# Head and rest of the activations in one 512-column matmul, summed by VectorE from a pair of banks

### Which function is being tuned?

```python
def swiglu(h, w_gate_up, w_down):
    gate, up = jnp.split(h @ w_gate_up, 2, axis=-1)
    return (jax.nn.silu(gate) * up) @ w_down

# first_block, for layer in range(2):
#   x = x + rms_norm(mixer(rms_norm(x, mix_pre_g[layer])), mix_post_g[layer])
#   x = x + rms_norm(swiglu(rms_norm(x, ffn_pre_g[layer]), w_gate_up[layer], w_down[layer]), ffn_post_g[layer])
```

### What does the change do?

The activations' head and rest become two halves of one tensor `XT`, and PSUM is allocated as four pairs of banks. In the two feed-forward parts of the first block, one matmul of 512 columns takes the head and the rest of the activations through a weight head; the weight rest adds to the 256 columns of the head alone. Each of the two feature tiles of a piece has a bank of its pair, with the head's sums in one half and the rest's in the other. VectorE adds the halves by a reduction, for the gate into `SG` (where ScalarE's Silu now works in place) and for the up part into `MT`, and multiplies there. The eviction of the last modulation piece moves one step ahead.

```diff
-        XTH = fixed("XTH", [P, 8, T], F32R)
-        XTL = fixed("XTL", [P, 8, T], F32R)
+        XT = fixed("XT", [P, 2, 8, T], F32R)
+        XTH, XTL = XT[:, 0, :, :], XT[:, 1, :, :]
...
+        PP = [ctx.enter_context(nc.psum_tensor(f"ps{i}", [P, 2, 512], F32)) for i in range(4)]
+        PS = [PP[i // 2][:, i % 2, :] for i in range(8)]
...
+        def pair_sums(*key):
+            return PP[BANK.get(key, 0) // 2][:, :, :].rearrange("p f (z t) -> p f t z", z=2)
...
+            def take_pair(*key):
+                order = {b: i + 8 * any(sig is a_small for sig, _ in frees) for i, (b, frees) in enumerate(free)}
+                _, b = min((max(order[b], order[b + 1]), b) for b in (0, 2, 4, 6) if b in order and b + 1 in order)
+                for z, frees in free:
+                    for sig, what in frees if z // 2 == b // 2 else ():
+                        pe.wait_ge(*sig.at(*what))
+                free[:] = [f for f in free if f[0] // 2 != b // 2]
+                BANK[key] = b
+                return PP[b // 2]
...
+            def paired(key, wt, n0, XX, ready):
+                o = take_pair(*key)
+                _, gs = piece(wsrc(wt, 0, 8, n0, 256), 8, 256)
+                for f in range(2):
+                    both = o[:, f, :].rearrange("p (z t) -> p z t", z=2)
+                    for i, g in enumerate(gs):
...
+                            pe.mm(both, a, XX[:, :, k, :], k == 0, k == 7, True)
+                            pe.wait_ge(*rest.at(g))
+                            m = pe.mm(o[:, f, 0:T], b, XX[:, 0, k, :], False, k == 7, True)
...
-                for _ in hidden(n, I["ffn_w_gate_up"][layer], XTH, XTL, half_ready(n), range(11)):
+                for _ in hidden_paired(n, I["ffn_w_gate_up"][layer], XT, half_ready(n)):
...
-                    act.act(SGt[:, :], ps(name, "g", c)[:, :], ACT.Silu).then_inc(*a_out.up(name, "sg", c))
+                    gate = SGt if name in PAIRED else ps(name, "g", c)
+                    act.act(SGt[:, :], gate[:, :], ACT.Silu).then_inc(*a_out.up(name, "sg", c))
...
-                yield
                 evict(17)
+                yield
                 yield
...
+            def hidden_paired(name, SGt, temps):
+                for c in range(11):
+                    tm = temps[c % 2][:, :]
+                    dve.wait_ge(*done(name, "g", c))
+                    dve.red(two(SGt[:, :]), pair_sums(name, "g", c), ALU.add).then_inc(*v_out.up(name, "gs", c))
+                    yield
+                    dve.wait_ge(*done(name, "u", c))
+                    if c >= 2:
+                        dve.wait_ge(*g_out.at(name, "hl", c - 2))
+                    dve.red(two(tm), pair_sums(name, "u", c), ALU.add).then_inc(*v_out.up(name, "us", c))
+                    dve.wait_ge(*v_out.at(name, "us", c))
+                    dve.wait_ge(*a_out.at(name, "sg", c))
+                    dve.tt(tm, tm, SGt[:, :], ALU.mult).then_inc(*v_out.up(name, c))
+                    yield
```

More of the change, by code:

```diff
@@ L315, in program @@
         WS = g_("WS", [P, 4, P])
-        PS = [ctx.enter_context(nc.psum_tensor(f"ps{i}", [P, 512], F32)) for i in range(8)]
+        PP = [ctx.enter_context(nc.psum_tensor(f"ps{i}", [P, 2, 512], F32)) for i in range(4)]
+        PS = [PP[i // 2][:, i % 2, :] for i in range(8)]
         every = []
@@ L406, in program @@
         wqkv, win = I["a_w_qkv"][0], I["w_in_2"][0]
+        PAIRED = ("f0", "f1")
         GATE_DVE, GATE_PE = (4, 10), (8, 14)
@@ L428, in take, with give_pair @@
                 return PS[b]
+            def take_pair(*key):
[7 more added lines that the diff above has]
+                return PP[b // 2]
+            def give_pair(key, sig, *what):
+                free.extend((BANK[key] + z, ((sig, what),)) for z in range(2))
             def give(key, sig, *what):
@@ L506, in stationary @@
                 look_ahead()
+            def paired(key, wt, n0, XX, ready):
[4 more added lines that the diff above has]
+                    for i, g in enumerate(gs):
+                        hh = WH[g % NHL][:, :].rearrange("p (k n) -> p k n", k=4)
+                        ll = rest_half(g).rearrange("p (k n) -> p k n", k=4)
+                        for kk in range(4):
+                            k = 4 * i + kk
+                            a, b = hh[:, kk, f * P:f * P + P], ll[:, kk, f * P:f * P + P]
+                            pe.wait_ge(*ready(k))
+                            pe.wait_ge(*cast.at(g))
+                            pe.mm(both, a, XX[:, :, k, :], k == 0, k == 7, True)
+                            pe.wait_ge(*rest.at(g))
+                            m = pe.mm(o[:, f, 0:T], b, XX[:, 0, k, :], False, k == 7, True)
+                        if f == 1:
+                            m.then_inc(*consumed.up(g))
+                            used.add(g)
+                GROUP[key] = gs[-1]
+                look_ahead()
             def moving(key, wt, row, n, kts, o, XH, XL, nk, ready):
@@ L572, in hidden, with hidden_paired @@
                     give((name, "u", c), v_out, name, c)
+                    yield 0
+            def hidden_paired(name, w_in, XX, ready):
+                for c in range(11):
+                    paired((name, "g", c), w_in, 256 * c, XX, ready)
+                    give_pair((name, "g", c), v_out, name, "gs", c)
+                    yield 0
+                    paired((name, "u", c), w_in, DFF + 256 * c, XX, ready)
+                    give_pair((name, "u", c), v_out, name, "us", c)
                     yield 0
@@ L1239, in hidden @@
                 for c in pairs:
-                    act.wait_ge(*done(name, "g", c))
+                    if name in PAIRED:
+                        act.wait_ge(*v_out.at(name, "gs", c))
+                    else:
+                        act.wait_ge(*done(name, "g", c))
                     if c > pairs[0]:
                         act.wait_ge(*v_out.at(name, c - 1))
-                    act.act(SGt[:, :], ps(name, "g", c)[:, :], ACT.Silu).then_inc(*a_out.up(name, "sg", c))
+                    gate = SGt if name in PAIRED else ps(name, "g", c)
+                    act.act(SGt[:, :], gate[:, :], ACT.Silu).then_inc(*a_out.up(name, "sg", c))
                     yield
@@ L1624, in ada @@
                 yield
+                evict(17)
                 yield
-                evict(17)
                 yield
@@ L2086, in block1_ffn @@
                 yield
-                yield from hidden(n, SG[0], MT, range(11))
+                yield from hidden_paired(n, SG[0], MT)
                 yield from rows(NF, scaled_rows(n + "d", n, MGF))
```

### Where does the old version spend its time?

One profiled execution on the slowest core, in us unless ns is written; L12 is line 12 of the kernel. 1 busy time (PEld: TensorE's weight loads), 2 busy tenths in 40 slices (PEclk: granted clock), 3 DMA queues, 4 the chain that ended last, 5 costly groups with the idle time before them and its releaser, 6 DMA issues.

```text
span 1641.1 us, 25527 instructions
## 1 busy us (share of the span) xinstructions
PE 1610.2 (98%) x10737; PEld 1438.7 (88%) x10737; DVE 985.5 (60%) x1664; ACT 827.2 (50%) x1191; POOL 149.2 (9%) x141
## 2 busy tenths in 40 slices
PE   7999999999999999999999999999999999989997
PEld 6888899987889989998899999889888888789986
DVE  5686744445645575446665666567747876654554
ACT  4565543443569854444454464444545546354442
POOL 1220010100002200111001100001000000001100
PEclk9999999999999999999999999999999999999999
DMA  9756866777663355556555576598572564575552
GB/s 322 248 193 231 269 215 225 245 247 245 223 207 105 127 188 185 180 190 219 182 180 177 183 151 185 178 193 167 137 153 70 130 173 164 180 251 169 185 195 77
DMA packets 224417, 309.46 MB, mean 189 GB/s; under 512 B 5004, under 2 KB 146720, under 8 KB 224304
## 3 DMA queue, kind: packets, MB, share of 16 engines
q1 hardware_dynamic: 222208, 301.55, 60.3%
q0 software_dynamic: 1664, 5.84, 1.1%
q10 hardware_dynamic: 432, 0.45, 0.1%
HBM read 306.77 MB, written 1.05 MB: 188 GB/s over the span
## 4 chain that ended last, share of the span: by engine, by line
PE 89%; DVE 6%; ACT 3%; issue 1%; DMA 0%; ACTq 0%; DVEq 0%
PE ps L144 86%; PE ps L147 2%; DVE wl L157 2%; DVE SM L167 1%; DVE MT L167 1%; ACT L153 1%; ACT wh L153 1%; ACT SA L153 1%; DVE X L167 0%; ACT FT L153 0%; DVE MT L164 0%; DMA X<-in_x_dram 0%; DVE SM L163 0%; DVE SA L167 0%; ACT YF L153 0%
## 5 line engine op out<-in xcount | busy, mean ns | idle before, releaser
L157 DVE TENSOR_TENSOR wl<-raw,wh 128x1024 fp32r<-128x1024 f32 x498 | 607.8, 1260 | 406.8 <-ACT wh L153 406.1
L153 ACT ACTIVATE wh<-raw 128x1024 fp32r<-128x1024 f32 x498 | 501.9, 1053 | 232.1 <-PE ps L144 117.7
L144 PE MATMUL ps<-XTH,wh 128*128 128x256 f32 x1792 | 510.8, 285 | 2.7 <-issue 1.9
L144 PE MATMUL ps<-XTH,wl 128*128 128x256 f32 x1792 | 502.8, 281 | 0.6 <-DVE wl L157 0.6
L144 PE MATMUL ps<-XTL,wh 128*128 128x256 f32 x1792 | 502.7, 281 | 0.0
L144 PEld LDWEIGHTS ps<-XTH,wh 128*128 128x128 f32 x1792 | 338.2, 189 | 15.5 <-issue 7.9
L144 PEld LDWEIGHTS ps<-XTL,wh 128*128 128x128 f32 x1792 | 338.2, 189 | 2.8 <-issue 2.4
L144 PEld LDWEIGHTS ps<-XTH,wl 128*128 128x128 f32 x1792 | 338.1, 189 | 0.8 <-DVE wl L157 0.8
L144 PE MATMUL ps<-wh,XTH 128*128 128x512 f32 x352 | 143.0, 406 | 0.0
L144 PE MATMUL ps<-wl,XTH 128*128 128x512 f32 x352 | 139.0, 395 | 0.0
L144 PE MATMUL ps<-wh,XTL 128*128 128x512 f32 x352 | 138.9, 395 | 0.0
(11 more groups left out here) (295 smaller groups left out, 1976.7 us busy)
## 6 DMA issues: line engine op xcount, KB each, us to landing
raw<-in_w_ffn_in_dram SPq DMA_DIRECT2D x66, 1024.0 KB, 5.1
raw<-in_ffn_w_gate_up_dram SPq DMA_DIRECT2D x44, 1024.0 KB, 5.1
raw<-in_w_in_dram SPq DMA_DIRECT2D x40, 1024.0 KB, 8.5
raw<-in_w_ada_dram SPq DMA_DIRECT2D x36, 1024.0 KB, 5.9
raw<-in_w_ffn_out_dram SPq DMA_DIRECT2D x30, 1024.0 KB, 5.1
raw<-in_ffn_w_down_dram SPq DMA_DIRECT2D x20, 1024.0 KB, 5.1
raw<-in_a_w_qkv_dram SPq DMA_DIRECT2D x12, 1024.0 KB, 7.2
raw<-in_kv_w_dram SPq DMA_DIRECT2D x8, 1024.0 KB, 6.1
```

The source lines that it names most:

```text
L144: return NOTHING if self.e is None else self.e.matmul(o, l, r, start=start, stop=stop, skip_group_check=skip)
L153: return self.e.activation(o, i, fn, bias=bias, scale=scale)
L157: return NOTHING if self.e is None else self.e.tensor_tensor(o, a, b, f)
```

### How fast was the old version?

| | |
|---|---|
| median of the runs | 1644.69 us |
| profiled execution: time / span | 1642.95 us / 1641.1 us |
| TensorE busy | 1610.2 us (98%) |
| VectorE busy | 985.5 us (60%) |
| ScalarE busy | 827.2 us (50%) |
| chain that ended last | PE 89%, DVE 6%, ACT 3%, issue 1% |
| mean granted clock of TensorE | 0.997 |
| 188.5 to 314.5 us (first of the two parts): PE / PE loads / DVE / ACT | 126.0 / 120.2 / 61.9 / 57.7 us |
| 606.1 to 735.0 us (second): PE / PE loads / DVE / ACT | 128.9 / 127.8 / 69.6 / 60.5 us |

### Did it help?

Run time stayed within half a per cent, down by 0.34%.

The changed kernel takes 1638.45 us (median of 6 runs, 1638.27 to 1639.06); the kernel before, beside it, 1644.39 us (6 runs, 1641.92 to 1646.55). The ratio is 0.9966 with a 95% interval of 0.9956 to 0.9977: it is faster by 3.8 to 7.2 us. The two profiled executions differ by 4.1 us of span (1641.1 and 1637.0 us), and it is this difference that the traces can place.

What follows compares the result with a forecast made beforehand. TensorE was taken to bound the feed-forward stages. About 1 us gained from 704 merged matmuls, against 0 to 3 us charged for stalls with the reductions otherwise just fitting, gave 1644 us, range 1639 to 1650 us.

Steps and rivals of the forecast that it cites:

- what bounds the stretch: Both hidden feed-forward stages: TensorE busy throughout, 126.0 of 126.0 us and 128.9 of 128.9 us, at the full granted clock.
- the added work is hidden: VectorE's reduction of 1024 sums, estimated 1.3 us, moves the next weight rests about 1.4 us later; should just fit.
- The 0 to 3 us set aside for stalls: Charge of 0 to 3 us for stalls here and there where side work breaks the bank pairs.
- The slow side that it named: Two-bank reduction takes twice the estimate: rests 0.8 us late in each of 22 up pieces, 17 us together, time 1661 us.
- the term for the merged matmul: Feed-forward parts: one 512-column matmul replaces two of 256, 704 times; gain about 1 us, 0.06% of the span.
- a stretch of 512-column matmuls in a row: Profile of the kernel before: eleven 512-column matmuls start within 2.33 us, 0.233 us apart, read as the merged matmul's cost.

### Why was the prediction wrong?

The kernel became faster by 5.9 us by the medians (interval 3.8 to 7.2 us), and the forecast had 1644 us, no difference to speak of, with a lower bound of 1639 us just above the measured 1638.45 us. The two stretches meant below are the two feed-forward parts of the first block, the second of them measured from its first matmul to the last of its down product; a pair is one matmul of 512 columns and the one of 256 that follows it, and does the work of three matmuls of 256.

**Right: what bounds the stretch.** The forecast said that TensorE sets the time of the gate and up products of both parts. After the change they are still matmuls end to end, but for one gap of 0.28 us, and the granted clock is 1.00 in both stretches before and after.

**Right: the added work is hidden.** It estimated 1.3 us for a reduction of 1024 sums and expected the next weight rests to come just in time. The reduction takes 1.21 us, and TensorE waits for no rest in either stretch. The 0 to 3 us set aside for stalls were mostly not needed: 0.28 us came. The slow side that it named, a reduction of twice the estimate, did not happen.

**Wrong: the term for the merged matmul.** The forecast took 0.233 us, from a stretch of 512-column matmuls in a row, as the cost of the new one, against 0.234 us for the two of 256 columns that it replaces, and got about 1 ns a pair, about 1 us in all. A pair takes 346.7 ns where three matmuls of 256 took 352.3 ns: 5.6 ns, times 704 is 3.9 us, of which the two parts show 3.6 us. In the alternation a 256 follows a 512 after 229.2 ns and a 512 follows a 256 after 117.5 ns.

**The main cause is the alternation of the two sizes.** Splitting the merged matmul, with everything else of the change kept, gave 1643.65 us against 1643.08 us of the kernel before: the gain is that matmul's. But the same matmuls in blocks of four of a size, no more of them than in the change, take 352.5 ns for the columns of a pair, and the second part 195.5 us instead of 193.3 us (195.1 us before the change): nothing is gained. With all of them at 512 columns the rate is 351.4 ns for 768 columns, although the stationary tiles still come from two buffers in turn. With the sizes alternating and all stationary tiles from one buffer (the weight rest's products left out) the pair is at 346.7 ns again and the second part at 193.3 us. So neither the bank layout, nor the number of matmuls, nor the change of stationary buffer does it. The 0.233 us that the forecast read was the right cost of a 512 after a 512, for these operands too; the step that failed was to carry that spacing from a stretch of one size to a stretch of alternating sizes, as if it belonged to the size alone. Nor does it belong to the direct neighbour alone: in the blocks of four a 256 follows the last 512 after 234.9 ns. Why TensorE is quicker when the sizes alternate is not shown by these runs. With the activations 96 bytes further on, blocks of four again took about 351 ns; the alternating order was not tried there, so whether its gain holds at other addresses is open.

**Left out: the moved eviction.** The forecast gave no term to the eviction of the last modulation piece, which the change makes one step earlier. It takes away a wait of 1.26 us in the last feed-forward stage; in the trace of the change the untouched matmuls behind it run 118.7 ns apart instead of 117.4 ns, which costs 1.1 us. That the missing wait causes this is not shown: with the matmuls in blocks of four the wait was gone too, and they ran 117.4 ns apart. With the eviction alone put back the kernel took 1639.28 us, and the interval of its ratio to the kernel before (0.9963 to 0.9983) overlaps that of the change.

**Open:** the medians differ by 5.9 us and the two traces by 4.1 us (spans of 1641.1 and 1637.0 us). The lower end of the interval, 3.8 us, covers that, and the kernel before spreads over 4.6 us from run to run where the change spreads over 0.8 us; what makes that spread was not tried. Beside the experiments the kernel before had a median of 1643.08 us over 18 runs, 4.6 us above the median of the change. Matmuls of 256 columns, 6784 of them in the kernel before, change their pace by 1.3 ns from stretch to stretch, which is enough for several microseconds; that this is the spread is not shown.

The Trainium skill, page "TensorE: Matmul & The Clock Gate", section "Back-to-back issue gap", gives N / 2.4 GHz + about 2.5 ns as the spacing of isolated matmuls at the full clock, and says that at large N this counts too much for a stream of weight loads and matmuls. By that formula three matmuls of 256 would take 327.5 ns and the pair 325 ns, an estimate from that page that makes the gain 2.5 ns a pair, 1.8 us in all. The traces do not agree: 117.4 ns for 256 columns and 227 to 234 ns for 512, each with its weight load, stand above the formula's 109 and 216 ns, and the pair saves 5.6 ns.

### What carries over to other kernels?

Where TensorE is the bound, read the spacing from start to start in a stretch with the same sequence of sizes, and not from a stretch of one size: here 4 ns in 233 ns were most of the 5.6 ns that a pair gained. When matmuls of two sizes have to run, try them in turn before sorting them by size; here that was worth 5.8 ns for each 768 columns. And when a wait in front of a long run of matmuls is taken away, look whether the run behind it keeps its pace before the wait is booked as a gain: here that run took 158.44 us in one trace without the wait and 157.37 us in another.

### What had not been expected of the hardware

- Matmuls of 256 columns run at one of three paces, 117.4, 118.7 or 120.0 ns apart, steady over tens of microseconds and at the same granted clock of 1.00. The pace can change at an interruption: with the merged matmul split, one feed-forward part had all three, with four small matmuls (0.44 us in all) between one pace and the next. In the last stage it was 117.4 ns behind a wait of 1.26 us, and without that wait 118.7 ns in the change and 117.4 ns with the matmuls in blocks of four, for the same instructions. What sets the pace is not shown.
- The spacing depends on where the operands lie. In the kernel before and in the change, matmuls of 512 columns with a stationary tile from `HTH` are 226.7 ns apart and those with one from `XT` 233.3 ns. With XT moved by 96 bytes and HTH by 128, the first are at 232 to 233 ns and the second at 226.7 ns, and matmuls of 256 columns in untouched stages at 120.0 ns, a pace that also occurs without the shift. That run took 1647.24 us, the slowest of all kernels with the same columns. The Trainium skill, page "SBUF — State Buffer", section "SBUF: two separate sides", has TensorE's reads waiting for no other engine, which no run here tests. Which of the addresses counts was not singled out.
